# Stores of the hidden state and of y issued from ScalarE's queue in place of SyncE's (hybrid decoder step, eight cores)

**Trace summary.** The page is one execution under the profiler, slowest core; times in us unless marked ns, Lnnn a source line. Parts: engine busy times, 40 slices in busy tenths (PEclk is TensorE's granted clock), DMA queues, the critical chain, the costliest instruction groups (busy, mean ns, idle before and its releaser), DMA issues.

```text
span 2883.6 us, 49970 instructions; the slowest of 8 cores (2848.7 to 2883.6 us)
## 1 busy us (share of the span) xinstructions
PE 2632.0 (91%) x14676; PEld 1296.4 (45%) x14676; DVE 1451.9 (50%) x3454; ACT 1399.2 (49%) x3354; POOL 748.1 (26%) x915
## 2 busy tenths in 40 slices
PE   1468999998999999999899899999999999988997
PEld 0234444443444444445455454444444444443456
DVE  0455364554546464535363647364746565564423
ACT  0345454544545454545454556455645455554433
POOL 2212423121131312132212132322223232322211
PEclk8679999999999999999899999999999999999999
DMA  9007897878856564767555434343434334352446
GB/s 191 10 1 113 151 208 158 215 169 195 190 160 182 139 181 130 202 161 209 178 176 172 140 125 147 125 147 124 142 132 148 123 125 154 124 154 70 154 147 226
DMA packets 158644, 432.42 MB, mean 150 GB/s; under 512 B 26208, under 2 KB 58848, under 8 KB 157408
## 3 DMA queue, kind: packets, MB, share of 16 engines
q1 hardware_dynamic: 134688, 358.70, 38.3%
q0 software_dynamic: 23696, 70.53, 16.1%
HBM read 446.33 MB, written 78.77 MB: 182 GB/s over the span
## 4 chain that ended last, share of the span: by engine, by line
PE 75%; DMA 7%; DVE 6%; issue 5%; POOL 3%; SPq 2%; ACT 2%; DVEq 0%; POOLq 0%; ACTq 0%
PE ps_all L799 26%; PE ps_all L785 26%; PE ps_all L918 8%; PE ps_all L829 6%; PE ps_all L817 3%; DMA s_wdn<-dn_bf 3%; POOL s_acc L1462 2%; PE ps_all L879 2%; DMA s_h<-xT 2%; DVE s_stat L1324 1%; PE ps_all L866 1%; DMA s_wdn<-w_dn 1%; PE ps_all L895 1%; DVE s_P L1202 1%; DVE s_xm L1220 1%
## 5 line engine op out<-in xcount | busy, mean ns | idle before, releaser
L799 PE MATMUL ps_all<-s_aT,s_wdn 128*128 128x512 bf16 (+3 forms) x4608 | 1018.7, 365 | 47.0 <-DMA s_wdn<-dn_bf 25.6
L785 PE MATMUL ps_all<-s_xm,s_wup 128*128 128x512 bf16 (+3 forms) x4608 | 1021.7, 364 | 23.6 <-DVE s_xm L1220 7.1
L1354 DVE TENSOR_TENSOR s_h<-s_h,ps_all 128x512 f32<-128x512 f32 (+3 forms) x720 | 462.5, 645 | 926.8 <-PE ps_all L799 748.5
L1127 ACT ACTIVATE ps_all<-ps_all 128x512 f32<-128x512 f32 (+3 forms) x576 | 317.2, 551 | 745.6 <-PE ps_all L785 745.3
L799 PEld LDWEIGHTS ps_all<-s_aT,s_wdn 128*128 128x128 bf16 x4608 | 443.4, 98 | 512.7 <-issue 85.5
L785 PEld LDWEIGHTS ps_all<-s_xm,s_wup 128*128 128x128 bf16 x4608 | 442.6, 98 | 483.1 <-issue 62.9
L1462 POOL TENSOR_TENSOR s_acc<-s_acc,s_sq 128x512 f32<-128x512 f32 (+3 forms) x270 | 319.1, 1182 | 254.0 <-ACT s_sq L1049 232.4
L1131 ACT ACTIVATE s_aT<-ps_all 128x512 bf16<-128x512 f32 (+3 forms) x576 | 323.9, 562 | 54.1 <-ACT ps_all L1127 1.8
L1049 ACT ACTIVATE s_sq<-s_h 128x512 f32<-128x512 f32 (+3 forms) x360 | 209.8, 592 | 248.1 <-DVE s_h L1354 122.2
L1462 POOL TENSOR_TENSOR s_acc<-s_sq 128x512 f32<-128x512 f32 (+3 forms) x45 | 53.1, 1179 | 846.9 <-ACT s_sq L1049 846.9
L1106 ACT ACTIVATE s_P<-ps_all,s_stat 128x256 bf16<-128x256 f32 x520 | 239.1, 479 | 25.9 <-DVE s_stat L1331 25.6
(11 more groups left out here) (123 smaller groups left out, 1807.0 us busy)
## 6 DMA issues: line engine op xcount, KB each, us to landing
s_wup<-up_bf SPq DMA_DIRECT2D x248, 512.0 KB, 3.8
s_wdn<-dn_bf SPq DMA_DIRECT2D x248, 512.0 KB, 4.7
s_wup<-w_up POOLq DMA_DIRECT2D x40, 512.0 KB, 9.6
s_wdn<-w_dn POOLq DMA_DIRECT2D x40, 512.0 KB, 11.5
s_h<-xT SPq DMA_DIRECT2D x40, 256.0 KB, 18.4
h_mid<-s_h SPq DMA_DIRECT2D x40, 256.0 KB, 10.0
s_h<-h_mid SPq DMA_DIRECT2D x40, 256.0 KB, 4.3
yT<-s_h SPq DMA_DIRECT2D x20, 512.0 KB, 3.2
```

The costliest lines, as they stand in the source:

```text
L785: r = pe.matmul(ps_t[u.bank][:, 0:g.n - g.c0], lhsT=wup_t[p % 3][:, k, (i % 2) * 128:(i % 2) * 128 + 128], rhs=x[:, k, g.c0:g.n], start=(k ...
L799: r = pe.matmul(ps_t[u.bank][:, 0:g.n - g.c0], lhsT=wdn_t[p % 3][:, fc, (c % 2) * 128:(c % 2) * 128 + 128], rhs=aT_t[S // 8 % 2][:, fc, 0: ...
L1127: act.activation(out=x, in_=x, func=AF.Relu).then_inc(A_RL, 1)
L1354: dve.tensor_tensor(out=h, in0=h, in1=ps_t[u.bank][:, 0:g.n - g.c0], op=ALU.add).then_inc(FREE[u.bank], 1)
```

**Starting point.**

| | before |
|---|---|
| three runs, us | 2892.73, 3296.86, 3022.16 |
| profiled execution, us | 2885.12 (span of its slowest core 2883.6) |
| spans of the 8 cores, us | 2848.7 to 2883.6 |
| TensorE busy (matmul), us | 2632.0 (91%) |
| VectorE / ScalarE / GpSimd busy, us | 1451.9 / 1399.2 / 748.1 |
| DMA traffic | 432.42 MB, mean 150 GB/s |
| stores of h: issues | 40 + 16 + 8 + 16 + 8 = 88 |
| stores of y: issues | 20 + 12 + 8 + 4 = 44 |

**Computes.**

```python
for l in range(DEPTH):                                   # DEPTH = 2
    q, k, v, u = _project(hp, ln1[l], w_in[l])           # RMSNorm, 1024 -> 1280
    q = _rope(q, pos_p)
    k = _rope(k, pos_p)
    a = _prompt_attention(q, k, v, attn_sinks[l])        # window of 128, learned sinks
    pm = _pool_mix(u, pos_p, L, pool_w[l], pool_scale[l])
    hp = hp + jnp.einsum('bte,ed->btd', jnp.concatenate([a, pm], axis=-1), w_out[l])
    hp = hp + _mlp(hp, ln2[l], w_up[l], w_down[l])       # relu(x w_up)^2 w_down, 1024 -> 4096 -> 1024
    ...                                                  # the same for the sample tokens, with cached k, v
y_prompt = _rmsnorm(hp, ln_f)[:, N_META:]
```

**Modification.** The two functions that issue the stores, with the semaphore waits ahead of them, move from SyncE's program to ScalarE's. Their places in the list of steps, their transfers and the semaphores that they raise stay as they are.

```diff
@@ act_program @@
+        def keep(g, c):
+            freed(use["dn", 32 * g.i + 24 + c][0])
+            for run in g.runs:
+                act.dma_start(out=hm_d[:, c, run.tok:run.tok + run.n], in_=h_t[g.slot][:, c, run.col:run.col + run.n]).then_inc(D_H[g.slot], 16)
+
+        def out(g, c):
+            x_done(act, g, 3, c)
+            for run in g.runs:
+                a = max(run.col, g.c0)
+                b, tok = run.col + run.n, run.tok + a - run.col
+                act.dma_start(out=yT_d[:, c - 1:c + 1, tok:tok + b - a], in_=h_t[g.slot][:, c - 1:c + 1, a:b]).then_inc(D_H[g.slot], 16)
...
+            elif k == "keep":
+                keep(s[1], s[2])
+            elif k == "out":
+                out(s[1], s[2])
@@ sp_program @@
-        def keep(g, c):
-            u = use["dn", 32 * g.i + 24 + c][0]
-            sp.wait_ge(FREE[u.bank], u.k + 1)
-            for run in g.runs:
-                sp.dma_start(out=hm_d[:, c, run.tok:run.tok + run.n], in_=h_t[g.slot][:, c, run.col:run.col + run.n]).then_inc(D_H[g.slot], 16)
-
-        def out(g, c):
-            x_done(sp, g, 3, c)
-            for run in g.runs:
-                a = max(run.col, g.c0)
-                b, tok = run.col + run.n, run.tok + a - run.col
-                sp.dma_start(out=yT_d[:, c - 1:c + 1, tok:tok + b - a], in_=h_t[g.slot][:, c - 1:c + 1, a:b]).then_inc(D_H[g.slot], 16)
...
-            elif k == "keep":
-                keep(s[1], s[2])
-            elif k == "out":
-                out(s[1], s[2])
```

**Estimate beforehand.** The prediction took TensorE to bound the kernel and summed 2885 us less 8 us of gain plus 15 us of unhidden ScalarE work to about 2892 us, no measurable change at 2%, with a range of 2860 to 3020 us.

**Effect.** Run time went up by 0.86%.

The changed kernel took 2909.54 us (median of 5 runs, 2904.85 to 2911.99). Against the kernel before the ratio is 1.0086, 95% interval 1.0054 to 1.0118: it became slower by 0.9%, some 25 us. Executions in which the cores of one die ran long at a lower granted clock are left out of all ratios, and three of the five runs of before in this comparison were of that kind, which is why their median, 3022.16 us, stands above 2909.54 us.

The account below looks back on a forecast made before the run.

Parts of the forecast that it names:

- What bounds the kernel: Where the change acts: TensorE, busy 2632.0 of 2883.6 us, rarely waiting for what SyncE's queue brings.
- Estimate for what does not: about 15 us: On ScalarE: a few added issues or waits hold the squared ReLU longer than TensorE's two banks last; about 15 us lost.
- 50 us forecast: On ScalarE: the change adds 132 store issues at 0.38 us each, 50 us, most of it hidden.
- I count 8 us of gain: Down projection: of 25.6 us waiting for weights, 8 us won by taking 132 stores out of SyncE's queue.
- within 2% as forecast: Whole kernel: no measurable change at 2%, chance 0.78; faster by over 2% had 0.05.
- The rival to the slower side: Six or seven 12.62 us issue stalls on ScalarE stop ReLU, then TensorE, about 80 us: 2965 us; slower by over 2%: 0.17.

**Why the prediction was right and wrong.**

**What bounds the kernel: right.** The prediction said that TensorE does, and that most of ScalarE's new work hides behind it. For the stores of h this held. The 88 of them took 37.6 us of issuing on ScalarE on the slowest core, and the second layer's first squared ReLU came 0.8 us earlier than before (mean of 8 cores, one execution of each kernel). Executions differ by more than that: in four variants that were run it came 4.1 to 12.0 us later than before, whether or not ScalarE issued the stores of h, so neither a loss nor a gain is shown. SyncE had waited 88.9 us for VectorE ahead of these stores. On ScalarE they stand four steps of the list behind the down projection whose sum they store, and no row of ScalarE's waits for that sum grew (ahead of the norms' squares 119.5 us after, 122.2 before). That this distance is the reason was not tried for h.

**The cause of the slowdown** is the semaphore wait ahead of each store of y, and not the store. ScalarE works through its instructions in order; with the wait for VectorE's normalised slice among them, the squared ReLU and the copies behind it stood still, up to 6.51 us at a time, until VectorE, which in that case had an attention tile's mask and maximum to do first, had written the slice. That wait alone, put into the kernel before with nothing issued by ScalarE, cost 0.87% (0.71 to 1.03), as much as the whole change (0.86%, 0.54 to 1.18). The loss lies in six stretches of the second layer, from the first squared ReLU of group 11 to that of group 17, in which y of groups 10 to 15 is stored. With the y stores back on SyncE these took 973.40 us on core 1, against 973.37 us before and 1003.96 us with the change. With the stores left on ScalarE but seven steps later in the list, the kernel took 0.9995 (0.9979 to 1.0012) of the time of before.

**The step that failed: "Estimate for what does not: about 15 us".** This was the part of ScalarE's new issues and waits that would not hide. The mechanism was named (waits that hold the squared ReLU for longer than TensorE's two banks last, which let it finish two up projections ahead of the ReLU), but the size was half of what it is: 31.6 us in the six stretches, mean of the 8 cores. The issues were sized about right (50 us forecast, 57.9 us on the slowest core); the waits were not. The estimate set ScalarE's idle time in total, 745.3 us, against the added waits, and idle time in total says nothing of the moment. The list puts each store of y one step behind its normalisation, and there ScalarE often arrives first: with the wait alone it had to wait at 18 of the 36 places on every core, 45.6 to 45.7 us in total. The waits of SyncE that had the same release, 73.4 us in 27, were the row to start from; they were treated as mostly hidden.

With the change ScalarE waited 38.8 us on core 1 for these slices (28.9 ahead of the ReLU, and 3.9, 3.7 and 2.3 ahead of three kinds of copies). This is a lower bound: where a slice is stored in several pieces, the trace puts the stop down to the issue, 16.9 us more in the second layer, and does not part the wait in it from the issues. In the six stretches of core 1 TensorE's time grew by 30.6 us: 23.2 us of idle time (52.8 against 29.6) and 7.4 us of matmuls that took longer (951.12 against 943.77 us).

**"I count 8 us of gain" (weight loads no longer behind stores in SyncE's queue): not shown.** On the slowest core TensorE's wait for down weights fell from 25.6 to 10.6 us, but the 25.6 us were the most of any core: over the 8 cores the mean was 16.9 us before and 12.1 us after. For all the weights of the MLP it was 26.1 and 23.5 us, and 31.6 us with the y stores seven steps later, also all on ScalarE. With the stores of h alone on ScalarE the runs (2882.26 and 2888.14 us) lie about where those of before do (2885.69 to 2891.79 us). A small gain may show after the first squared ReLU of the last group, where y of the last two groups is stored: on core 1 the stores stopped ScalarE and then TensorE for 4.38 us there, the waits for weights fell from 4.4 to 0.8 us (mean of 8 cores), and this stretch came out no longer.

**The direction** of the sum (more lost than won) was right, its amount was not: plus 7 us forecast, plus 24 us between the two profiled executions (2909.54 less 2885.12). The range of 2860 to 3020 us holds the time, and the change is within 2% as forecast; but it is clear of noise, since the interval of the ratio (1.0054 to 1.0118) leaves out 1.

**The rival to the slower side, stalls of 12.62 us in the issue itself, occurred only in a smaller form, and did not make the loss.** On the slowest core the longest issue of a store of h on ScalarE took 1.52 us (median 0.33 us), and all of them took 37.6 us where they took 59.0 us on SyncE, in whose queue they stood among the weight traffic. On the other seven cores the longest took 1.8 to 4.0 us. On core 6 six stores took 6.51 us, one of them 3.81 us, and held the next squared ReLU for 6.09 us, but TensorE did not stop (start us, us, engine, line; in brackets the idle time before):

```profile
978.93 6.51 ACTq L1167 DMA_DIRECT2D h_mid<-s_h  x6
985.54 0.58 ACT L1127 ACTIVATE ps_all<-ps_all 128x512 f32<-128x512 f32 x1 [6.09 <-issue]
984.83 1.89 PE L799 MATMUL ps_all<-s_aT,s_wdn 128*128 128x512 bf16 x8
986.56 2.76 PE L829 MATMUL ps_all<-s_win,s_xa 128*128 128x512 bf16 x16
```

Such stalls can reach TensorE: with the y stores seven steps later, on the slowest core of the profiled execution, issues of stores of h took up to 5.2 us, and TensorE stood 2.85 us for a copy behind one of them.

**What to carry to other kernels.**

Before an issue is moved to a computing engine, look first at the wait ahead of it, not at the issue: it now stops everything behind it on that engine (here up to 6.51 us at a time), and here it was harmless where it was already satisfied when the engine got there. If the store isn't urgent, place it later in that engine's order: here seven steps turned a loss of 0.9% into none. Idle time in total was no measure of slack here; read the timeline at the places where the new wait will stand, and on more than one core.

**What the runs showed of the hardware.**

**An issue on ScalarE can run beside its computing.** In the kernel with the stores moved seven steps later, ScalarE's timeline on core 1 has the store's 0.38 us beginning inside an activation, and the next instruction follows at its usual pitch:

```profile
2525.03 0.47 ACT L1106 ACTIVATE s_P<-ps_all,s_stat 128x256 bf16<-128x256 f32 x1
2525.15 0.38 ACTq L1174 DMA_DIRECT2D yT<-s_h  x1
2525.38 0.20 ACT L1106 ACTIVATION_READ_ACCUMULATOR s_P<-ps_all,s_stat 128x1 f32 x1
```

So this issue, whose wait was satisfied, cost ScalarE nothing there.

**A short stop of TensorE can cost more than its length.** Around the end of a wait of 4.37 us for ScalarE, at 2075.29 us, the granted clock of the changed kernel is 0.50, that is 1.2 GHz of 2.4; the stretches before and after it have 1.00. Windows of core 1: window, its length, busy us and instructions of TensorE, its weight loads, VectorE, ScalarE and GpSimd, granted clock, DMA share, GB/s:

```profile
2060.00:2069.00 9.00, 9.00 (x56) 4.01 (x54) 6.87 (x20) 4.18 (x13) 2.70 (x5) 1.00 0.58 192
2073.10:2079.90 6.80, 4.61 (x11) 1.61 (x12) 1.06 (x2) 3.00 (x6) 0.03 (x1) 0.50 0.41 133
2080.00:2088.00 8.00, 8.00 (x45) 3.84 (x44) 6.08 (x20) 5.33 (x21) 3.84 (x7) 1.00 0.31 100
...
2548.00:2556.00 8.00, 7.46 (x47) 3.65 (x48) 3.57 (x11) 3.88 (x14) 3.87 (x6) 1.00 0.77 267
2561.20:2568.00 6.80, 4.19 (x10) 1.50 (x11) 0.92 (x2) 5.56 (x16) 0.00 (x0) 0.50 0.31 108
```

The same happened around 2561.20 us, after a stop of 5.32 us: six matmuls of 128x512 took 2.72 us there, while eight took 1.89 us before it. Not every stop did this: after one of 2.83 us, which ended at 2548.54 us, the clock is 1.00. From the first squared ReLU of group 11 to that of group 17 on core 1 the mean clock went from 0.99 to 0.98, which fits the 7.4 us by which the matmuls there took longer.
